# Four post-norms of a two-block transformer: squares straight into the TensorE sum, pairs of tiles, and filler matmuls in the pauses

### What is the reference?

```python
def rms_norm_2(x, g):
    xf = x.astype(jnp.float32)
    y = xf * lax.rsqrt(jnp.mean(xf * xf, axis=-1, keepdims=True) + NORM_EPS)
    return (y * g.astype(jnp.float32)).astype(x.dtype)
...
    for i in range(DEPTH):
        j = i // 2
        if i % 2 == 0:
            h = rms_norm_2(x, ev_pre_g[j])
            h = even_mixer(h, ...)
            x = x + rms_norm_2(h, ev_post_g[j])
        else:
            h = rms_norm_2(x, od_pre_g[j])
            h = odd_mixer(h, od_w_in[j], od_w_out[j])
            x = x + rms_norm_2(h, od_post_g[j])
        h = conv_ffn(rms_norm_2(x, ffn_pre_g[i]), ffn_w_up[i], ffn_conv_w[i], ffn_conv_b[i], ffn_w_down[i])
        x = x + rms_norm_2(h, ffn_post_g[i])
```

### Which lines change?

At each post-norm:

- ScalarE squares the last tiles of a mixer's output straight from the matmul's bank, and the square of the last tile goes into TensorE's sum by itself and no longer through VectorE's accumulator `acc`.
- The norm weight is multiplied in when the output is evicted (for the conv stages just behind it). What is left after the inverse root is a multiplication by `inv` and an addition to x, both on pairs of tiles in most groups.
- The squares of the new x are taken by groups too, into two buffers, and summed by groups.
- In front of `mix_o`, ScalarE makes the rounded high part from x with the norm weight as its scale, and VectorE makes the low part in one instruction; the scaled copy is gone.
- Halves of weight splits are moved: one low half ahead of the wait for the last mixer unit, one behind it, and in `conv_0` the last low part ahead of the last eviction.
- TensorE does 5 matmuls on constants after the post-norm's sum, and in front of the conv stages 4 more after the second sum; their result isn't read.
- The output is stored in four parts, each when its pair of tiles is done.

The core of the diff:

```diff
+AFTER = {"mix_e": "norm", "conv_0": "late", "mix_o": "norm", "conv_1": "out"}
...
+def split_hi_half(c, u, half):
+
+    raw, slot, n = u % RAW, u % SPLIT, SIZES[u] // 2
+    s = slice(half * n, (half + 1) * n)
+    if half == 0:
+        c.act.wait_ge(c.raw_in[raw], 16 * (u // RAW + 1))
+        c.act.wait_ge(c.unit_done, u - SPLIT + 1)
+    c.act.activation(c.whi[:, slot, s], c.wraw[:, raw, s], ACT.Copy).then_inc(c.hi_ready, 1)
+
+
...
+        for g, (first, n) in enumerate(groups or ()):
+            if first + n == k + 1:
+                group_sums_pe(c, cnt, groups, g)
...
+POST_GROUPS = {"norm": ((0, 2), (2, 2), (4, 2), (6, 1), (7, 1)), "late": ((0, 1), (1, 1), (2, 2), (4, 2), (6, 2)),
+               "out": ((0, 2), (2, 2), (4, 2), (6, 2))}
+def feature_sums_pe(c, sq, first, counted=None):
+    tiles_ = sq.shape[1] // T
+    for i in range(tiles_):
+        v = sq[:, i * T:(i + 1) * T]
+        start = first and i == 0
+        if counted is None or i < tiles_ - 1:
+            last = c.pe.matmul(c.ps_sum[:, 0:T], c.mean_d[:, :], v, start=start, stop=False)
+            continue
+        c.pe.matmul(c.ps_sum[:, 0:P], c.mean_d[:, :], v[:, 0:P], start=False, stop=False).then_inc(counted, 1)
+        last = c.pe.matmul(c.ps_sum[:, P:T], c.mean_d[:, :], v[:, P:T], start=False, stop=True).then_inc(c.sum_done, 1)
+    return last
+def busy_pe(c, n):
+    for _ in range(n):
+        c.pe.matmul(c.ps_t[:, 0:T], c.mean_d[:, :], c.taps[:, 0:T], start=True, stop=True)
+def group_buffer(c, g):
+    return c.hsq if g % 2 else c.sq2
+def group_sums_pe(c, cnt, groups, g):
+    if g == 0:
+        c.pe.wait_ge(c.inv_ready, cnt.norm)
+    c.pe.wait_ge(c.t_sq, cnt.group + g + 1)
+    sq = group_buffer(c, g)[:, 0:groups[g][1] * T]
+    if g == len(groups) - 1:
+        feature_sums_pe(c, sq, False, c.t_summed)
+        cnt.group += len(groups)
+        cnt.norm += 1
+    else:
+        feature_sums_pe(c, sq, g == 0).then_inc(c.t_summed, 1)
+def post_norm_pe(c, cnt, kind):
+    c.pe.wait_ge(c.sq_added, cnt.sq + KD - 1)
+    c.pe.wait_ge(c.inv_ready, cnt.norm)
+    c.pe.wait_ge(c.hn_inv, cnt.hn)
+    feature_sums_pe(c, c.acc, True)
+    c.pe.wait_ge(c.sq_ready, cnt.sq + KD)
+    feature_sums_pe(c, c.sq[:, (KD - 1) % 2, :], False, c.sq_added)
+    cnt.sq += KD
+    cnt.norm += 1
+    if kind == "out":
+        return
+    busy_pe(c, 5)
+    if kind == "norm":
+        for g in range(len(POST_GROUPS[kind])):
+            group_sums_pe(c, cnt, POST_GROUPS[kind], g)
+        busy_pe(c, 4)
+def post_norm_act(c, cnt, kind, gain):
+    inverse_act(c, cnt)
+    if kind == "out":
+        return
+    groups, u = POST_GROUPS[kind], cnt.split
+    split_hi_half(c, u, 0)
+    if kind == "norm":
+        split_hi_half(c, u, 1)
+    for g, (first, n) in enumerate(groups):
+        c.act.wait_ge(c.post_added, cnt.post + g + 1)
+        if kind == "late":
+            for k in range(first, first + n):
+                c.act.activation(c.xhi[:, k, :], c.x[:, k, :], ACT.Identity,
+                                 scale=c.gains[:, gain + k:gain + k + 1]).then_inc(c.xhi_ready, 1)
+        if g >= 2:
+            c.act.wait_ge(c.t_summed, cnt.group + g - 1)
+        c.act.activation(group_buffer(c, g)[:, 0:n * T], c.x2[:, first * T:(first + n) * T], ACT.Square).then_inc(c.t_sq, 1)
+        if kind == "late" and first + n == KD // 2:
+            split_hi_half(c, u, 1)
+    cnt.split += 1
+    cnt.post += len(groups)
+    cnt.group += len(groups)
+    if kind == "late":
+        cnt.xn += KD
+        cnt.unscaled += KD
+def post_norm_dve(c, cnt, kind, gain, half=False):
+    if half:
+        split_lo_half(c, cnt.split, 1)
+        cnt.split += 1
+    groups = POST_GROUPS[kind]
+    inverse_dve(c, cnt)
+    def wide(v, g):
+        first, n = groups[g]
+        return v[:, first:first + n, :]
+    def scaled(g):
+        both = c.inv[:, :].unsqueeze(1).to_broadcast([P, groups[g][1], T])
+        c.dve.tensor_tensor(wide(c.xn, g), wide(c.xn, g), both, ALU.mult).then_inc(c.post_scaled, 1)
+    def added(g):
+        c.dve.wait_ge(c.post_scaled, cnt.post + g + 1)
+        c.dve.tensor_tensor(wide(c.x, g), wide(c.x, g), wide(c.xn, g), ALU.add).then_inc(c.post_added, 1)
+    def rests(g):
+        first, n = groups[g]
+        for k in range(first, first + n):
+            c.dve.wait_ge(c.xhi_ready, cnt.xn + k + 1)
+            c.dve.scalar_tensor_tensor(c.xlo[:, k, :], c.x[:, k, :], c.gains[:, gain + k:gain + k + 1],
+                                       c.xhi[:, k, :].bitcast(F32), ALU.mult, ALU.subtract).then_inc(c.xlo_ready, 1)
+    for g in range(len(groups) + 2):
+        if g < len(groups):
+            scaled(g)
+        if 0 < g <= len(groups):
+            added(g - 1)
+        if kind == "late" and g > 1:
+            rests(g - 2)
+    if kind == "late":
+        cnt.xn += KD
+        cnt.unscaled += KD
+    cnt.post += len(groups)
+    split_below(split_lo, c, cnt, cnt.split + 1)
...
-        add_squares(c, cnt, n, n == 0, 0)
+        if conv is None or n < KD - 1:
+            add_squares(c, cnt, n, n == 0, 0)
+        else:
+            dve.wait_ge(c.sq_ready, cnt.sq + KD)
         if ahead is not None:
             ahead_lo_dve(c, cnt, n, None, 0)
+        if conv is not None:
+            dve.tensor_scalar(c.xn2[:, s], c.xn2[:, s], c.gains[:, post + n:post + n + 1], None, ALU.mult).then_inc(c.post_gained, 1)
+    if conv is not None:
+        cnt.gained += KD
+        dve.wait_ge(c.post_gained, cnt.gained)
...
-def post_norm_dve(c, cnt, gain, ahead=None):
-    split_below(split_lo, c, cnt, cnt.split + 1)
-    inverse_dve(c, cnt)
-    for k in range(KD + (2 if ahead is not None else 1)):
-        if k < KD:
-            c.dve.scalar_tensor_tensor(c.xn[:, k, :], c.xn[:, k, :], c.gains[:, gain + k:gain + k + 1],
-                                       c.inv[:, :], ALU.mult, ALU.mult).then_inc(c.post_scaled, 1)
-        if 0 < k <= KD:
-            c.dve.wait_ge(c.post_scaled, KD * cnt.post + k)
-            c.dve.tensor_tensor(c.x[:, k - 1, :], c.x[:, k - 1, :], c.xn[:, k - 1, :], ALU.add).then_inc(c.post_added, 1)
-            if ahead is not None:
-                c.dve.wait_ge(c.post_added, KD * cnt.post + k)
-                ahead_dve(c, ahead, k - 1, None)
-        if ahead is not None and 1 < k <= KD + 1:
-            ahead_lo_dve(c, cnt, k - 2, None, 0)
-    if ahead is not None:
-        cnt.xn += KD
-    split_below(split_lo, c, cnt, cnt.split + 1)
-    cnt.post += 1
-    cnt.sq += KD
-def post_norm_act(c, cnt, ahead=False):
-    inverse_act(c, cnt)
-    if cnt.post == 3:
-        return
-    split_below(split_hi, c, cnt, cnt.split + 1)
-    all_squares_act(c, cnt, c.x, c.post_added, KD * cnt.post + 1, ahead=ahead)
-    cnt.post += 1
...
-            c.act.wait_ge(c.bank_free, cnt.out)
+            if src is c.x:
+                c.act.wait_ge(c.bank_free, cnt.out)
+            else:
+                c.act.wait_ge(c.unit_done, u + 1)
             if cnt.sq >= 2:
                 c.act.wait_ge(c.sq_added, cnt.sq - 1)
-            c.act.activation(c.sq[:, k % 2, :], src[:, k, :], ACT.Square).then_inc(c.sq_ready, 1)
+            c.act.activation(c.sq[:, k % 2, :], src[:, k, :] if src is c.x else bank[:, (k - n) * T:(k - n + 1) * T],
+                             ACT.Square).then_inc(c.sq_ready, 1)
...
-        split_below(split_lo, c, cnt, min(u + 3, last + 1) if post else u + 3 if u < last else u + 2)
+        split_below(split_lo, c, cnt, min(u + 3, last + 1) if post is not None else u + 3 if u < last else u + 2)
+        if post is not None and u == last:
+            split_lo_half(c, last + 1, 0)
         c.dve.wait_ge(c.unit_done, u + 1)
         bank = bank_of(c, cnt.out)[:, 0:wide * T]
         s = slice(n * T, (n + wide) * T)
-        if post:
-            ins = c.dve.tensor_copy(c.xn2[:, s], bank)
-        else:
-            ins = c.dve.tensor_tensor(c.x2[:, s], c.x2[:, s], bank, ALU.add)
-        ins.then_inc(c.bank_free, 1)
+        if post is not None:
+            c.dve.wait_ge(c.sq_ready, cnt.sq + n + wide)
+            for k in range(n, n + wide):
+                ins = c.dve.tensor_scalar(c.xn2[:, k * T:(k + 1) * T], bank[:, (k - n) * T:(k - n + 1) * T],
+                                          c.gains[:, post + k:post + k + 1], None, ALU.mult)
+            ins.then_inc(c.bank_free, 1)
+            for k in range(n, min(n + wide, KD - 1)):
+                add_squares(c, cnt, k, k == 0, 0)
+            cnt.out += 1
+            continue
...
-            sp.wait_ge(c.post_added, 4 * KD)
-            sp.dma_start(h["out"], c.x).then_inc(c.out_stored, 16)
-            sp.wait_ge(c.out_stored, 16)
+            stored = sum(len(POST_GROUPS[kind]) for kind in ("norm", "late", "norm"))
+            for g, (first, n) in enumerate(POST_GROUPS["out"]):
+                sp.wait_ge(c.post_added, stored + g + 1)
+                sp.dma_start(h["out"][:, first:first + n, :], c.x[:, first:first + n, :]).then_inc(c.out_stored, 16)
```

(87 more changed lines are left out.)

18 lines of the change are left out of this document (5 added, 13 removed).

### What did one profiled run look like?

The page is one execution under the profiler, slowest core; times in us unless marked ns, Lnnn a source line. Parts: engine busy times, 40 slices in busy tenths (PEclk is TensorE's granted clock), DMA queues, the critical chain, the costliest instruction groups (busy, mean ns, idle before and its releaser), DMA issues.

```text
span 1787.0 us, 29053 instructions
## 1 busy us (share of the span) xinstructions
PE 1682.4 (94%) x10712; PEld 1503.9 (84%) x10712; DVE 1229.5 (69%) x2029; ACT 949.1 (53%) x1643; POOL 14.2 (1%) x20
## 2 busy tenths in 40 slices
PE   6999999899999999998999999888999898879997
PEld 5888897698888888887888889777999787779986
DVE  6666656667777777676677766757777566478765
ACT  5555553555555555566555555355665442366652
POOL 1000000000000000000000000000000000000000
PEclk9999999999999999999999999988999999989998
DMA  7454563245546554641355456214554553134452
GB/s 277 165 188 145 193 216 112 89 174 191 188 146 210 195 190 150 202 167 54 124 195 188 146 199 220 69 39 164 187 180 146 193 193 117 44 141 178 167 164 87
DMA packets 47361, 285.61 MB, mean 160 GB/s; under 512 B 5996, under 2 KB 6892, under 8 KB 23968
## 3 DMA queue, kind: packets, MB, share of 16 engines
q1 hardware_dynamic: 44640, 278.94, 44.4%
q10 hardware_dynamic: 2240, 4.67, 0.7%
q0 software_dynamic: 384, 0.68, 0.1%
HBM read 283.22 MB, written 1.05 MB: 159 GB/s over the span
## 4 chain that ended last, share of the span: by engine, by line
PE 86%; DVE 7%; ACT 4%; issue 2%; DMA 0%; ACTq 0%; DVEq 0%
PE ps_gemm L129 33%; PE ps_gemm L137 15%; PE ps_gemm L140 15%; PE ps_gemm L139 8%; PE ps_gemm L138 8%; DVE s_wlo L89 3%; PE ps_gemm L796 1%; ACT s_whi L80 1%; PE ps_s L796 1%; PE ps_gemm L821 1%; PE ps_sum L192 1%; PE ps_gemm L793 0%; PE ps_sum L745 0%; ACT s_work L844 0%; PE ps_gemm L1166 0%
## 5 line engine op out<-in xcount | busy, mean ns | idle before, releaser
L89 DVE TENSOR_TENSOR s_wlo<-s_wraw,s_whi 128x1024 fp32r<-128x1024 f32 (+3 forms) x608 | 630.2, 1078 | 407.3 <-ACT s_whi L80 407.2
L80 ACT ACTIVATE s_whi<-s_wraw 128x1024 fp32r<-128x1024 f32 (+3 forms) x608 | 540.1, 936 | 411.3 <-PE ps_gemm L140 206.6
L129 PE MATMUL ps_gemm<-s_xr,s_whi 128*128 128x256 f32 x2192 | 405.8, 288 | 10.6 <-DVE s_xr L253 7.9
L129 PEld LDWEIGHTS ps_gemm<-s_xr,s_whi 128*128 128x128 f32 x2192 | 347.2, 194 | 16.4 <-issue 10.8
L129 PE MATMUL ps_gemm<-s_xr,s_wlo 128*128 128x256 f32 x1096 | 312.4, 285 | 0.0
L137 PE MATMUL ps_gemm<-s_xr,s_whi 128*128 128x512 f32 x704 | 279.1, 398 | 4.9 <-DVE s_mem_v L699 3.1
L140 PE MATMUL ps_gemm<-s_xr,s_whi 128*128 128x512 f32 x704 | 278.6, 397 | 0.0
L129 PEld LDWEIGHTS ps_gemm<-s_xr,s_wlo 128*128 128x128 f32 x1096 | 212.7, 194 | 0.0
L137 PE MATMUL ps_gemm<-hid_r,s_whi 128*128 128x512 f32 x528 | 208.1, 394 | 0.0
L140 PE MATMUL ps_gemm<-hid_r,s_whi 128*128 128x512 f32 x528 | 208.0, 394 | 0.0
L139 PE MATMUL ps_gemm<-s_xr,s_wlo 128*128 128x256 f32 x704 | 197.2, 280 | 0.0
(11 more groups left out here) (358 smaller groups left out, 2171.5 us busy)
## 6 DMA issues: line engine op xcount, KB each, us to landing
s_wraw<-in_stream_dram SPq DMA_DIRECT2D x178, 1024.0 KB, 4.8
s_wraw<-in_stream_dram SPq DMA_DIRECT2D x96, 704.0 KB, 4.0
s_wraw<-in_stream_dram SPq DMA_DIRECT2D x16, 768.0 KB, 4.3
s_wraw<-in_stream_dram SPq DMA_DIRECT2D x14, 512.0 KB, 3.3
s_room<-in_o_bias_dram ACTq DMA_DIRECT2D x1, 1536.0 KB, 9.7
s_room<-in_mem_dram SPq DMA_DIRECT2D x4, 256.0 KB, 4.8
s_x<-in_x_dram SPq DMA_DIRECT2D x1, 1024.0 KB, 4.9
s_room<-in_e_alibi_dram ACTq DMA_DIRECT2D x1, 1024.0 KB, 5.9
```

What stands on the lines that cost most here:

```text
L80: c.act.activation(c.whi[:, slot, s], c.wraw[:, raw, s], ACT.Copy).then_inc(c.hi_ready, 1)
L89: last = c.dve.tensor_tensor(c.wlo[:, slot, s], c.wraw[:, raw, s], c.whi[:, slot, s].bitcast(F32), ALU.subtract)
L129: last = pe.matmul(out, a, b, start=start and i == 0, stop=stop and i == 2, skip_group_check=skip)
```

### How long did it take before?

| | before |
|---|---|
| time, median of 3 | 1781.4 us |
| profiled execution, its own time / span | 1789.15 us / 1787.0 us |
| TensorE busy (matmul) | 1682.4 us, 94% |
| VectorE busy | 1229.5 us, 69% |
| ScalarE busy | 949.1 us, 53% |
| mean granted TensorE clock | 0.977 |
| low part of a weight unit (line 89), mean of one, mostly 128x1024 | 1078 ns |
| from the last product of `mix_e` to the first of `conv_0` | 1216.57 to 1231.50 us |
| from the last product of `mix_o` to the first of `conv_1` | 1566.43 to 1583.33 us |
| first product of `mix_o`; its eighth tile of x is ready | 1431.13 us; 1440.44 us |
| VectorE per tile in front of `mix_o` (lines 585, 589, 274, 281) | 0.40 + 0.34 + 0.35 + 0.34 us |
| first instruction of the post-norm behind `conv_1`; end of the span | 1773.20 us; 1787.0 us |

### What was expected?

TensorE bounds the kernel, but at the four post-norms a chain through ScalarE, VectorE and TensorE's sums does. Gains of 4.4, 5, 4.5, 3.3 and 0 to 3 us sum to 17 to 20, taken as 17: 1764.5 us, range 1757 to 1774.

### Did it help?

Change in run time: -0.44%.

The kernel after the change took 1775.93 us (median of 14 executions, 1772.08 to 1780.51), the kernel before 1783.86 us beside it (14 executions, 1779.08 to 1788.79). The ratio is 0.9956 with a 95% interval of 0.9941 to 0.997: 7.9 us less (5 to 11), where 17 had been forecast. The profiled execution had its own time of 1772.08 us, the lowest of the 14.

A forecast was written before the change was run, and what follows sets the result against it.

The forecast's parts named there:

- The end: At the kernel's end, the norm loses 1.3 us and three quarters of the store overlap it, 2 us more: 3.3 us.
- The pause behind mix_e: Between mix_e's last product and conv_0's first, 14.9 us shrink to 10.5, a gain of 4.4 us.
- The first term: In the pause behind mix_e, eviction, sum and inverse root take 2 us.
- VectorE's 5 us for the pairs: In the pause behind mix_e, VectorE scales and adds eight tiles as pairs in 5 us, not 5.9.
- The third term: In the pause behind mix_e, the last square, sum and inverse root take 2 us.
- The last term: In the pause behind mix_e, the first rounded tile takes 1.5 us.
- The pause behind mix_o: Behind mix_o, the pause of 16.9 us should lose 5 us.
- In front of mix_o: VectorE's tile cost falls from 1.43 to about 1.0 us, 3.3 over eight; with moved split and missing accumulation, 4.5 us.
- The start of conv_0 at a higher clock: The first products of conv_0 may run at a higher clock, worth 0 to 3 us.
- The fillers keep the clock up, so that the sums follow VectorE: At the post-norms, fillers keep TensorE at full speed, sums cost half their former price, and TensorE follows VectorE.
- The rival that was named: Fillers at half speed before waiting work (0.85 us each, nine at two places) eat the gain, split evictions delay projections: 1783 us.

### Why was the prediction right on the side and wrong on the size?

The forecast was 1764.5 us, a gain of 17 us; the kernel took 1775.9 us, against 1783.9 for the old one beside it, and gained 7.9. The main cause of the gain is the filler matmuls, which hold TensorE's clock up through the sums of the second norm, together with the faster chain that they serve: without the fillers the changed kernel took 1781.2 us, 5.3 us more than with them and hardly less than the 1782.3 of the old one, and the fillers alone in the old kernel took 1779.7. The traces place 1.8 and 1.1 of these 5.3 us at the two pauses and 1.5 in front of mix_o. The second cause is the end of the kernel, 3.2 us, which needs no filler. The two pauses show why neither the fillers nor the rest of the change is enough there (one execution each; the stretch from the end of the sums to the next product is 2.5 us in all):

| us | mix_e: last product to first square summed | sums | pause | mix_o: the same | sums | pause |
|---|---|---|---|---|---|---|
| old kernel, second execution | 5.4 | 6.6 | 14.5 | 7.4 | 6.4 | 16.3 |
| change without fillers | 5.8 | 6.2 | 14.6 | 8.8 | 5.6 | 16.9 |
| fillers alone | 5.4 | 5.5 | 13.4 | 7.6 | 5.3 | 15.4 |
| whole change | 5.8 | 4.5 | 12.8 | 8.8 | 4.5 | 15.7 |

All that the pauses gained lies in the sums, 2.1 and 1.9 us. With the fillers alone VectorE still needs 5.9 us for scaling and adding eight tiles, with the pairs 5.0; that the pairs are what separates the last two rows is read from this, as no run has them alone. The part ahead of them, which the new eviction and squares were to shorten, became longer, by 0.4 and 1.4 us. The other gains lie at the end and in front of mix_o (2.5 us).

- *The end: 3.3 us forecast, 1.3 from the norm and 2 from the store.* It was 3.2 us (13.8 to 10.6 us), 1.8 of them from the store in four parts. Right.
- *The pause behind mix_e: from 14.9 to 10.5 us, a gain of 4.4.* The base was high: a second execution of the old kernel had 14.5. The new pause was 12.8 us, a gain of 1.7. The forecast was 2 us for eviction, sum and inverse root, 5 for the pairs, 2 for the last square, sum and inverse root, and 1.5 for the first rounded tile. The first term was 2.6 us, 0.4 of it because the accumulated squares and the last tile are summed one after the other, and then the second low half held VectorE for another 0.5 us. VectorE's 5 us for the pairs was right (5.0). The third term was 3.2 us: the sums end 2.1 us after VectorE's last addition. ScalarE waits there for a buffer that TensorE gives back; behind mix_o, where the same 2.1 us were measured, 1.7 us remained with three of the eight tiles left out of the sums, so that 0.4 us is shown to be TensorE's and the rest stays open. The last term was right.
- *The pause behind mix_o: a gain of 5 us.* It was 0.6. This is the step that failed outright: the forecast worked out mix_e's path alone, with 2 us for eviction, sum and inverse root, and carried its gain over. Behind mix_o this path took 6.0 us. TensorE's sum started 3.9 us after the last product, against 3.4 before, because ScalarE's rounding of the next unit (2.0 us) held back the squares, and a low half of 1.2 us stood in front of the last eviction. With the low halves moved behind the eviction that wait was 3.5 us, with the rounding behind the squares too 2.1 us. Then the first square waits for a pair to be scaled and added, which is 0.8 us more than for one tile.
- *In front of mix_o: a gain of 4.5 us.* It was 2.5. The 1.2 us counted for the moved split and the missing accumulation came: the first product stands 5.8 us behind the last one of conv_0, not 7.1. VectorE's cost per tile also fell as forecast, from 1.43 to about 1.0 us, but of the 3.3 us counted for that only 1.2 reached the time: from its first product on TensorE's own work on the eight tiles fills 10.3 us with 0.2 us of idle time, so VectorE no longer sets the pace there. Without the fillers this stretch gave about 1 us, once 1.6 us are taken off by which products far behind the norm ran slower in that execution.
- *The start of conv_0 at a higher clock: 0 to 3 us.* It was worth nothing: conv_0 took 192.5 us in the first profile of the old kernel, but 189.9 in the second, and 189.8 after. A slow start was read as a property of the kernel from one execution.
- *The fillers keep the clock up, so that the sums follow VectorE.* The mechanism is right: behind mix_e the first pair of squares took 1.10 us with fillers and 2.04 without, the granted clock 1.00 against 0.52. But they don't do it always. Of five executions with fillers two (the whole change, and the fillers alone) kept the full clock behind mix_e, and in three, whose order of work or number of sums differed a little, it fell to 0.50 during a part of the sums. And it is partly luck: the first sum behind mix_o, after 3.9 us of idle time, took 0.70 us in one execution and 1.22 in another that has the same code in mix_o; in the old kernel, after 3.4 us, it took 1.22 us in one execution and 0.70 in the next. The Trainium skill, page "TensorE: Matmul & The Clock Gate", section "What's actually happening", says that the monitor behind the clock runs free of the kernel, so that the moment of a switch differs between runs; by that rule, the traces agree.

The rival that was named, fillers running at half speed in front of waiting work, did show behind mix_o, but cost little: there the fillers ended at 1563.0 us, 0.3 us after the first squares were ready. The sums behind them ran at full clock, and the pause was 15.7 us, against 16.9 without fillers.

### What carries over to other kernels?

A chain of small operations across engines is worth shortening only when the slowest of them is shortened: here TensorE's sums at half clock took back all that VectorE and ScalarE had won in the pauses, and with the fillers the sums were 1.8 us shorter behind mix_e and 1.1 us behind mix_o. Before work is moved "ahead of a wait", look what the engine has to do at the moment when that wait ends, and who else it waits for: 1.2 us put in front of the last eviction cost 0.45 us of its chain, as ScalarE's squares were late as well. Pairs cost VectorE less, but the first square then waits for two tiles. And profile the kernel before twice before two profiles are subtracted: the stretch that the change doesn't touch tells how much of the difference is not the change's, here 4.6 of 16.7 us, with 2.7 more at the start of conv_0.

### What did the runs show of the hardware?

The same code with the same idle time ahead may find either clock. The first sum behind mix_o in the two executions of the old kernel:

```profile
1569.81 1.22 PE L180 MATMUL ps_sum<-s_acc,s_mean_d 128*128 128x256 f32 x2 [3.39 <-DVE s_acc L555]
```

```profile
1561.89 0.70 PE L180 MATMUL ps_sum<-s_acc,s_mean_d 128*128 128x256 f32 x2 [3.38 <-DVE s_acc L555]
```

The granted clock of these sums was 0.50 and 1.00. A float32 sum of two tiles (four instructions) took 1.10 us at full and 2.04 us at half clock. On VectorE, scaling or adding 128x512 float32 took 0.60 us in a row of such, against 0.34 to 0.40 for 128x256, so a pair saves 0.13 us an operation on average (2 x (0.40 + 0.33) - 1.20 = 0.26 us for both); the scaling of one tile, at 0.40 us, also multiplied by the norm weight.
